# Reordering rotations, first masks, first attention units and gating in a two-mixer layer

### What is the reference?

```python
def nsa_mixer(q, kc, vc, ks, vs, kw, vw, gate_logits, ...):
    k_cmp = compress_blocks(kvh(kc), pos_k, w1_k, w2_k)
    v_cmp = compress_blocks(kvh(vc), pos_v, w1_v, w2_v)
    s_cmp = jnp.einsum('bgrsd,bgcd->bgrsc', qh, k_cmp) * SCALE      # q without rotation
    p_cmp = masked_softmax(s_cmp, cmp_end[None, :] <= pos[:, None])
    o_cmp = jnp.einsum('bgrsc,bgcd->bgrsd', p_cmp, v_cmp.astype(f32))
    ...
    q_rot = partial_rope(qh, pos)                                   # ks, kw are rotated too
    # per block of 128 queries: o_sel (selected blocks: all 8 of 8 here) and o_win (window of 512)
    ...
    o = g[..., 0:1] * o_cmp + g[..., 1:2] * unblock(o_sel) + g[..., 2:3] * unblock(o_win)

def rwkv7_step(state, inp):
    r_t, w_t, k_t, v_t, kk_t, a_t = inp
    sa = jnp.einsum('bhvk,bhk->bhv', state, -kk_t)
    state = (state * w_t[:, :, None, :] + sa[..., None] * (kk_t * a_t)[:, :, None, :]
             + v_t[..., None] * k_t[:, :, None, :])
    y = jnp.einsum('bhvk,bhk->bhv', state, r_t)
    return state, y

def hybrid_layer(x, ...):
    o_nsa = nsa_mixer(...) * jax.nn.silu(g_nsa)
    o_rwkv = rwkv7_mixer(...) * jax.nn.silu(g_rwkv)
    return x + jnp.concatenate([o_nsa, o_rwkv], axis=-1) @ w_out
```

### Which lines change?

Rotations 4 and 5 move from between the transpositions to directly behind the scores, ahead of the softmax. Units 0 to 2 come ahead of the first transposition, unit 3 ahead of the second. GpSimd's sum of a rotation is a method of its own, and the sums of rotations 2 and 3 as well as of 4 and 5 are issued after both cosine products. The four first masks of the recurrence are issued with the transpositions 8 to 11 of the recurrence, not with its pairs 8 to 11. The product with the gate is issued ahead of the mask and maximum of the same step. The plan has only two steps of the recurrence between the compressed keys and rotation 4.

```diff
@@ class Sparse @@
-    order += [("values", 0, 0), ("rope", 2, 0), ("rope", 3, 0), ("scores", 0, 0), ("scores", 1, 0), ("softmax", 0, 0),
-              ("turn", 0, 0), ("rope", 4, 0), ("turn", 1, 0), ("rope", 5, 0)]
-    order += [("unit", n, 0) for n in range(62)] + [("mix", 0, 0), ("unit", 62, 0), ("unit", 63, 0), ("unit", 64, 0), ("mix", 1, 0)]
+    order += [("values", 0, 0), ("rope", 2, 0), ("rope", 3, 0), ("scores", 0, 0), ("scores", 1, 0), ("rope", 4, 0),
+              ("rope", 5, 0), ("softmax", 0, 0), ("unit", 0, 0), ("unit", 1, 0), ("unit", 2, 0), ("turn", 0, 0), ("unit", 3, 0),
+              ("turn", 1, 0)]
+    order += [("unit", n, 0) for n in range(4, 62)] + [("mix", 0, 0), ("unit", 62, 0), ("unit", 63, 0), ("unit", 64, 0), ("mix", 1, 0)]
@@ gpsimd @@
+            if what == "scores" and n == 1:
+                self.rotated(pool, 2)
+                self.rotated(pool, 3)
@@ tensor @@
                 if n >= 4:
-                    pe.wait_ge(self.s_pt, n - 3)
+                    pe.wait_ge(self.s_t2, n - 1)
...
             if what == "turn":
                 pe.wait_ge(self.s_n, 5)
-                pe.wait_ge(self.s_t2, 3 + n)
+                pe.wait_ge(self.s_t2, 5 + n)
@@ rotate @@
         nc.gpsimd.tensor_tensor(m.t1[:, n % 2, :], x, m.cos[:, :], ALU.mult).then_inc(self.s_t1, 1)
+        if n < 2:
+            self.rotated(pool, n)
+        if n == 5:
+            self.rotated(pool, 4)
+            self.rotated(pool, 5)
+
+    def rotated(self, pool, n):
+        m, x = self.m, self.m.ct[:, self.jobs[n], :]
         pool.wait_ge(self.s_t1, n + 1)
         pool.wait_ge(self.s_t2, n + 1)
         if n == 2:
             pool.wait_ge(self.s_cs, 1)
-        nc.gpsimd.tensor_tensor(x, m.t1[:, n % 2, :], m.t2[:, n % 2, :], ALU.add).then_inc(self.s_rot, 1)
+        self.nc.gpsimd.tensor_tensor(x, m.t1[:, n % 2, :], m.t2[:, n % 2, :], ALU.add).then_inc(self.s_rot, 1)
@@ weights @@
+        if n >= 22 and n % 16 == 6:
+            self.gated(dve, n // 16 - 1)
         if n < N and n % 2 == 0:
...
-        if n >= 22 and n % 16 == 6:
-            self.gated(dve, n // 16 - 1)
@@ class Recurrent, gpsimd @@
-            if what == "pair" and n == 8:
+            if what == "turn" and n == 8:
                 pool.wait_ge(self.i_sm, 16)
                 pool.wait_ge(*self.projected)
-            if what == "pair" and n in (8, 9, 10, 11):
+            if what == "turn" and n >= 8:
                 pool.wait_ge(self.s_pc, 2 * n - 14)
                 self.masked(pool, n - 8)
@@ first_layer @@
-    second = spread(split - chunks, keys) + spread(tail - split, sparse.n - keys)
+    scored = sparse.order.index(("rope", 4, 0))
+    second = spread(split - chunks, keys) + spread(2, scored - keys) + spread(tail - split - 2, sparse.n - scored)
```

### What does the profiler show before the change?

How to read it: one execution, slowest core, us unless ns; L and a number is a source line. 1 busy time by engine, 2 the same in 40 slices (tenths; PEclk the granted TensorE clock), 3 DMA queues, 4 the chain that set the end, 5 groups by cost and what they waited for, 6 DMA issues and landing times.

```text
span 1781.3 us, 28373 instructions
## 1 busy us (share of the span) xinstructions
PE 1716.8 (96%) x11758; PEld 1380.8 (78%) x11758; DVE 944.2 (53%) x1607; ACT 477.9 (27%) x1039; POOL 796.9 (45%) x607
## 2 busy tenths in 40 slices
PE   9999989998899999899999999999999999999999
PEld 7778777766667877687888888878876788888887
DVE  5776246776555466746666651233434456666311
ACT  3111124545232344413222220123222322222100
POOL 3444235201544223348555554553333766555542
PEclk9999989999999999999999999999999999999999
DMA  5224201000324122123232233222121223233322
GB/s 196 83 83 132 72 16 38 3 2 3 133 86 154 37 95 65 60 72 107 96 95 95 95 99 102 95 81 72 52 68 60 84 84 107 95 95 102 99 95 71
DMA packets 44797, 146.05 MB, mean 82 GB/s; under 512 B 5319, under 2 KB 7256, under 8 KB 44542
## 3 DMA queue, kind: packets, MB, share of 16 engines
q1 hardware_dynamic: 44670, 144.25, 25.2%
HBM read 141.59 MB, written 4.08 MB: 82 GB/s over the span
## 4 chain that ended last, share of the span: by engine, by line
PE 66%; DVE 3%; POOL 2%; ACT 1%; issue 1%; DMA 0%; DVEq 0%; SPq 0%; POOLq 0%; ACTq 0%
PE all_p_bank L216 20%; PE all_p_bank L218 19%; PE all_p_bank L217 19%; POOL b_wlo L196 1%; PE all_p_bank L2572 1%; PE all_p_bank L2359 1%; PE all_p_bank L2601 1%; PE all_p_bank L2335 1%; POOL b_sm L290 1%; PE all_p_bank L2589 0%; PE all_p_bank L2086 0%; PE all_p_bank L3051 0%; PE all_p_bank L2346 0%; PE all_p_bank L3071 0%; PE all_p_bank L3064 0%
## 5 line engine op out<-in xcount | busy, mean ns | idle before, releaser
L196 POOL TENSOR_TENSOR b_wlo<-b_raw,b_whi 128x512 fp32r<-128x512 f32 x470 | 628.7, 1360 | 690.4 <-DVE b_whi L181 687.9
L216 PE MATMUL all_p_bank<-b_hi,b_whi 128*128 128x512 f32 x1232 | 496.2, 403 | 8.1 <-issue 3.6
L218 PE MATMUL all_p_bank<-b_hi,b_wlo 128*128 128x512 f32 x1232 | 481.1, 390 | 0.0
L217 PE MATMUL all_p_bank<-b_lo,b_whi 128*128 128x512 f32 x1232 | 480.4, 390 | 0.0
L181 DVE CAST b_whi<-b_raw 128x1024 fp32r<-128x1024 f32 x238 | 186.8, 791 | 407.0 <-PE all_p_bank L218 391.9
L216 PEld LDWEIGHTS all_p_bank<-b_hi,b_whi 128*128 128x128 f32 x1232 | 231.6, 188 | 69.8 <-issue 20.2
L218 PEld LDWEIGHTS all_p_bank<-b_hi,b_wlo 128*128 128x128 f32 x1232 | 231.5, 188 | 49.5
L217 PEld LDWEIGHTS all_p_bank<-b_lo,b_whi 128*128 128x128 f32 x1232 | 231.8, 188 | 48.9 <-issue 4.1
L216 PE MATMUL all_p_bank<-f_mhi,b_whi 128*128 128x512 f32 x352 | 136.9, 389 | 0.0
L217 PE MATMUL all_p_bank<-f_mlo,b_whi 128*128 128x512 f32 x352 | 136.9, 389 | 0.0
L218 PE MATMUL all_p_bank<-f_mhi,b_wlo 128*128 128x512 f32 x352 | 136.9, 389 | 0.0
(11 more groups left out here) (462 smaller groups left out, 2543.9 us busy)
## 6 DMA issues: line engine op xcount, KB each, us to landing
b_raw<-in_w_up SPq DMA_DIRECT2D x88, 512.0 KB, 3.4
b_raw<-in_w_down SPq DMA_DIRECT2D x44, 512.0 KB, 3.4
b_raw<-in_w_in SPq DMA_DIRECT2D x32, 512.0 KB, 3.4
b_raw<-in_w_out SPq DMA_DIRECT2D x24, 512.0 KB, 3.5
b_raw<-in_w_gla SPq DMA_DIRECT2D x22, 512.0 KB, 3.5
b_raw<-in_w_diff SPq DMA_DIRECT2D x20, 512.0 KB, 3.5
all_x<-in_x SPq DMA_DIRECT2D x16, 256.0 KB, 4.9
b_raw<-in_w_mem SPq DMA_DIRECT2D x8, 512.0 KB, 3.5
```

Of the source, the lines that this page charges most:

```text
L196: ins = self.nc.gpsimd.tensor_tensor(self.lo[:, n % SLOTS, c], self.raw[:, n % RAWS, c], self.hi[:, n % SLOTS, c].bitcast(F32), ALU.subtract)
L216: nc.tensor.matmul(acc, lhsT=left[0], rhs=right[0], start=first, stop=False)
L217: nc.tensor.matmul(acc, lhsT=left[0], rhs=right[1], start=False, stop=False)
L218: return nc.tensor.matmul(acc, lhsT=left[1], rhs=right[0], start=False, stop=last)
```

### How fast was the old version?

| | before |
|---|---|
| device time, median of 3 | 1780.72 us (1780.57 to 1783.97) |
| the profiled execution's own time | 1783.24 us |
| span of the profile | 1781.3 us |
| TensorE matmul busy | 1716.8 us, 96% |
| VectorE busy | 944.2 us, 53% |
| GpSimd busy | 796.9 us, 45% |
| ScalarE busy | 477.9 us, 27% |

### Did it help?

New time over old: 0.9915, so faster.

The changed kernel takes 1766.49 us (median of four runs, 1765.12 to 1769.29) against 1781.76 us for the kernel before in the same comparison: 15.3 us less, a ratio of 0.9915 with a 95% interval of 0.9898 to 0.9932.

What follows compares the result with a forecast made beforehand. TensorE, running in order, was taken to bound the stretch. Waits of 10.4 us less about 3 us of new ones gave 7 to 8 us, nothing for the clock: 1773 us predicted, range 1767 to 1778.5 us.

Steps and rivals of the forecast that it cites:

- That TensorE bounds the stretch, and that what leaves its hole comes off the end: TensorE, busy 96% of the span, works 18.65 of 29 us from 256 to 285 us; time removed there shortens the end.
- That neither old wait stays: First transposition's 5.29 us wait for the softmax and three level matmuls' 1.39, 2.11, 1.61 us for VectorE lose their old form.
- That new waits of about 3 us come, 1 to 2 at the first unit: First unit waits 1 to 2 us for the last rotation; next scores wait another 1 to 2 us for the first exponentials.
- That the low clock remains and counts for nothing: In the stretch from 256 to 285 us, TensorE's granted clock of 0.82 was expected to remain; nothing counted for it.
- That waits elsewhere change by half a microsecond at most: The earlier gating touches only short waits outside the hole: at most half a microsecond either way.
- The way to a slower time: Units ahead of transpositions wait on GpSimd and VectorE, TensorE idles as before, low clock covers more: about 4 us, 1785 us; slower 0.05.

### Why was the prediction right in direction and half in size?

The main cause of the 15.3 us is the new order of rotations and units together with the plan that holds the recurrence back behind the compressed scores: with these two alone the kernel took 1770.01 us against 1781.05 (11.0 us). Neither does it alone. The plan alone took 1779.98 us against 1781.78 (1.8 us), and all of the change but the plan took 1774.78 against 1781.05 (6.3 us, with the early masks and gating in it; the order by itself was not run). Early masks and gating took 1778.99 against 1781.05 by themselves (2.1 us) and are worth some 4 us on top of order and plan. With the old order and the new plan TensorE stands 10.4 us at the transposition of the compressed weights, for the softmax; with the new order and the old plan it stands 8.6 us at the first levels of the recurrence, for VectorE operations behind the softmax. Only with both does it have work that needs neither: waits of 4.0 us for the last rotation and 2.2 us for the levels remain.

The forecast took the waits behind the compressed scores, 10.4 us, as a hole of which 3 us would stay, and put the low clock at nothing and the waits elsewhere at half a microsecond at most. The steps that failed are these last two terms: TensorE's busy time fell by 6.3 us and its waits elsewhere by 5.3 us. The hole gave 3.9 us instead of 7 to 8. These errors go opposite ways, so that the forecast came within 7 us of the measured time is in part luck.

- **That TensorE bounds the stretch, and that what leaves its hole comes off the end**: right. The stretch with the change in it fell by 15.5 us in the profiles, and the time behind it is 1322.2 and 1322.5 us.
- **That neither old wait stays**: half right. The 5.3 us at the transposition went. The waits of the level matmuls for VectorE fell from 5.1 to 2.2 us and did not go. The early masks were not what they hung on: masks and gating alone left 5.1 us there, and took 1778.99 us in all.
- **That new waits of about 3 us come, 1 to 2 at the first unit**: too small. The first unit waits 4.04 us, and the hole keeps 6.5 us of idle time where 10.4 had been. What was wrong in it is that TensorE's own work would last to about 257 us, partly at the low clock, a figure that no row gave. That work ran at full clock, began with scores that came 2.8 us earlier (26.6 instead of 29.3 us behind the hidden layer's first matmul), and was through at 249.57 us (252.5 us on the scale of before). VectorE and GpSimd, one behind the other, were ready at 253.56 us (256.5 us on that scale, 2 us sooner than the 258.5 us forecast), but TensorE was through 4.5 us sooner.
- **That the low clock remains and counts for nothing**: wrong, and the largest miss. The same number of matmuls took 6.3 us less busy time, of which an estimated 4.6 us are the clock: TensorE worked 14.5 us at half clock before, in three stretches, and 5.3 us after, in one. The 64 score matmuls alone took 4.62 us before and 3.76 us after. This rests on one profile of each kernel. Busy time was 209.4 to 212.3 us in the five profiles with the new plan and 215.4 to 217.1 us in the three with the old one. Yet less time at the low clock need not be a gain: filling the wait at the first unit with dummy matmuls kept the clock up behind it and saved nothing (1767.27 us). It counts only where TensorE does not wait behind it.
- **That waits elsewhere change by half a microsecond at most**: wrong. Idle time outside the hole fell by 5.3 us. The two waits for the gating, 1.7 us, went, and with them the 2.2 us before the first of the recurrence's state products (L1530), which no profile with the new plan shows and all three with the old one do. The rest is the sum of smaller waits.
- **The way to a slower time**, in which the units wait on GpSimd and VectorE in turn, at a price of 4 us that no row gave: the first unit waited 4.0 us for GpSimd, but in place of a longer wait. With the transpositions back ahead of the units the kernel took 1771.2 us, 4.7 us of the gain lost.

In sum 3.9 + 5.3 + 6.3 = 15.5 us stand against a forecast of 7 to 8 + 0 + 0.

On the clock, the Trainium skill, page "TensorE: Matmul & The Clock Gate", section "HAM oscillation — how this bites in real kernels", says that idle gaps between pieces of work make TensorE start the next piece at half clock. The trace agrees where a wait precedes the fall: 30 pair products behind 4.04 us of idle time took 3.42 us at a granted clock of 0.50, and 32 took 1.93 us when half of that wait had been filled. That section does not cover the first fall in the kernel before, which came while the profile shows no gap in TensorE's work.

What stays open is what decides when the clock falls. In the profiles it fell during the scores with the old plan and not with the new one, but the order of the work does not settle it alone: with orders and plan but without the early masks and gating, TensorE ran the same instructions up to the scores, at the same distance of 26.6 us, and the clock fell right behind them, while in the changed kernel it stayed up until the wait. So it is not shown that the change will always gain the 4.6 us.

### What carries over to other kernels?

In programs that run in order on several engines, an order that takes one wait away often only brings TensorE to the next one; look for what it will stand at next, and hold back work that needs nothing for that place, since the held-back work alone gave 1.8 us here, all the rest of the change 6.3 us, and both together 15.3 us. Split a gain by a stretch between two matmuls that both kernels share, into busy and idle time with equal matmul counts: most of the fall in busy time was the clock here (4.6 of 6.3 us), and a sum that leaves it out can miss by as much as the waits. Count less time at the low clock as a gain only where no wait for another engine follows behind it.

### What did the runs show of the hardware that was not expected?

The granted clock can fall while the profile shows no gap in TensorE's work. Busy time of the kernel before in three short stretches, columns as in the other such rows (the granted clock is the third number from the end):

```profile
246.00:248.00 2.00, 2.00 (x39) 1.85 (x34) 0.09 (x1) 0.60 (x1) 0.00 (x0) 1.00 0.00 0
248.00:250.00 2.00, 2.00 (x32) 2.00 (x30) 0.00 (x0) 0.00 (x0) 0.00 (x0) 0.71 0.00 0
250.00:252.00 2.00, 2.00 (x20) 1.94 (x20) 1.09 (x2) 0.00 (x0) 1.05 (x1) 0.50 0.00 0
```

The clock goes from 1.00 to 0.50 with TensorE busy all 6 us, mostly with the 64 score matmuls (64 rows, 31 columns), then with pair products. In the three profiles with the old plan these score matmuls took 4.47 to 4.62 us, in the five with the new plan 3.76 us. In one of these five, with orders and plan but without the early masks and gating, the clock fell behind the scores, again with TensorE busy throughout:

```profile
246.00:250.00 4.00, 4.00 (x34) 2.73 (x34) 3.62 (x5) 0.60 (x1) 3.66 (x3) 0.57 0.00 0
```

At the start the clock takes one of several courses, whatever the kernel: over the first 16 us its mean was 0.81 before and 1.00 after, and between 0.80 and 1.00 in the six experiments. Where the first matmul of the hidden layer stands goes with it: 213.9 to 214.2 us in the four profiles with 1.00, 215.8 us in the one with 0.89, 216.5 to 216.8 us in the three with 0.80 or 0.81. That alone would make a spread of some 3 us between runs of one kernel, an estimate, as each kernel was profiled once. The Trainium skill, page "TensorE: Matmul & The Clock Gate", section "Part 1: The HAM clock gate (the "warmup" mystery)", says that the clock starts throttled until activity releases it, and that the point of release varies from run to run. The granted clock does not show that here: all eight profiles read 1.00 up to 8 us, and what varies in them is a later fall, which four of the eight have. The durations agree with it better: the 26 opening matmuls took 4.5 to 5.9 us, where the 16 of the same shape in the filled wait took 2.05 us, a rate at which 26 would take 3.3 us.
